# A two-layer decoder kernel: attention scores on half the rows, rotation by a shuffle, and the first half tile's expert loaded in the router stage

### Which function is being tuned?

```python
# layer 0: two softmaxes per head, subtracted
s = jnp.einsum('bqhmd,bkhmd->bhmqk', qblk, k).astype(jnp.float32) * scale
s = jnp.where(kpos[None, :] <= qpos[:, None], s, -jnp.inf)
p = jax.nn.softmax(s, axis=-1)
a = p[:, :, 0] - lam * p[:, :, 1]
# layer 1: a 128-block against itself and the block before it, with a sink in the softmax
s = jnp.einsum('bnqkgd,bnskd->bnkgqs', qb, kb).astype(jnp.float32) * (SWA_HEAD_DIM ** -0.5)
pr = jax.nn.softmax(jnp.concatenate([s, sink], axis=-1), axis=-1)[..., :-1]
o = jnp.einsum('bnkgqs,bnskd->bnqkgd', pr.astype(vb.dtype), vb).reshape(B, S, SWA_QW)
# both: 8 of 64 channels of q and k are rotated against their partners 8 channels on
return jnp.concatenate([x1 * c - x2 * s, x2 * c + x1 * s, rest], axis=-1)
# experts
gu = lax.ragged_dot(xs, w_gate_up, group_sizes)
hid = jax.nn.silu(gu[:, :EXPERT_HIDDEN]) * gu[:, EXPERT_HIDDEN:]
y = lax.ragged_dot(hid, w_down, group_sizes) * flat_w[order][:, None].astype(hid.dtype)
```

### Which lines change?

In both attentions the permutation by matmul is gone. DVE now makes the partner copy itself by `stream_shuffle` within each 32 partitions, so a rotation has four DVE steps: shuffle, times cosine, times sine, add. In the differential attention the keys are kept once, and the two halves' scores are taken from rows 0 to 63 and rows 64 to 127 of Q and K: `scores` issues the two halves' matmuls alternately, and then the two masks.

In the window attention the columns of the query blocks are regrouped, so that each block holds one key head's queries in both halves, and the keys of a key head are needed in both halves: two SBUF-to-SBUF DMAs per j copy them (`double_keys`). `scores` first writes the mask for all four heads (two bf16 matmuls of 512 columns), then four float32 matmuls on 64 rows each. Probabilities are divided by their sums before they are turned, by POOL, in place, 128 x 1024 elements a step (128 x 512 in the first two). `weigh` now has 64 columns of V as weights and 256 columns of turned probabilities moving, and its result comes out turned already, so `turn_out` and DVE's scaling are gone. DVE copies all of the turned probabilities in one instruction; ACT's copy is gone. There are three buffers of probabilities in place of two. PE's order in a step becomes `scores(s+2)`, `weigh(s-1)`, `turn(s)`.

In the router three small DVE instructions behind the running sums count the experts without a half tile before the first one, which is that expert's number; SP reads it and issues the four DMAs of 1 MB into `hT` there, and no longer at the head of the expert stage.

The diff, cut to its core:

```diff
+partner = [i + 8 if i < 8 else i - 8 if i < 16 else i for i in range(32)]
...
-        def swap_halves():
-            for n in range(2):
-                ins = nc.tensor.matmul(C[:, 512 * n:512 * n + 512], rot[:],
-                                       raw[:, 512 * n:512 * n + 512], start=True, stop=True)
-            ins.then_inc(swapped, 1)
...
+            pe.wait_ge(exped, j * 16 + 2 * n)
+            for f in range(0, w, 512):
+                f1 = min(w, f + 512)
+                for m in range(2):
+                    half = slice(64 * m, 64 * m + 64)
+                    nc.tensor.matmul((A, B)[m][:, f:f1], qk[half, 0, n * P:(n + 1) * P],
+                                     qk[half, 1, f:f1], start=True, stop=f1 != w)
             for m in range(2):
-                pair = (A, B)[m]
-                pe.wait_ge(exped, j * 16 + 2 * (n - 1) + m + 1)
-                for f in range(0, w, 512):
-                    f1 = min(w, f + 512)
-                    nc.tensor.matmul(pair[:, f:f1], qk[:, 0, n * P:(n + 1) * P],
-                                     Kz[m][:, f:f1], start=True, stop=f1 != w)
-                nc.tensor.matmul(pair[:, w - P:w], ident_b[:], mask_b[:, 1, :],
+                nc.tensor.matmul((A, B)[m][:, w - P:w], ident_b[:], mask_b[:, 1, :],
                                  start=False, stop=True).then_inc(scored, 1)
...
-            for t, parts in enumerate([[(qk[:, 0, :], 0, P)], [(Kz[0], 0, 64), (Kz[1], 64, 128)]]):
+            for t, turned in ((0, tmp[:, :]), (1, qk[:, 2, :])):
+                at = j * 8 + 4 * t
                 dve.wait_ge(raw_done, j * 2 + t + 1)
+                dve.wait_ge(o_turned, j * 2)
+                dve.sem_inc(passed, 1)
+                nc.vector.stream_shuffle(turned, raw[:, :], partner).then_inc(rope_step, 1)
                 dve.wait_ge(scored, j * 16)
-                for dst, lo, hi in parts:
-                    ins = nc.vector.tensor_tensor(dst[lo:hi, :], raw[lo:hi, :], rope[lo:hi, 0, :], ALU.mult)
-                ins.then_inc(rope_step, 1)
-                dve.wait_ge(rope_step, j * 6 + 3 * t)
-                dve.wait_ge(o_turned, j * 2)
-                dve.wait_ge(swapped, j * 2 + t + 1)
-                nc.vector.tensor_tensor(tmp[:, :], C, rope[:, 1, :], ALU.mult).then_inc(rope_step, 1)
-                dve.wait_ge(rope_step, j * 6 + 3 * t + 2)
-                for dst, lo, hi in parts:
-                    ins = nc.vector.tensor_tensor(dst[lo:hi, :], dst[lo:hi, :], tmp[lo:hi, :], ALU.add)
-                ins.then_inc(rope_step, 1)
+                nc.vector.tensor_tensor(qk[:, t, :], raw[:, :], rope[:, 0, :], ALU.mult).then_inc(rope_step, 1)
+                dve.wait_ge(rope_step, at + 1)
+                nc.vector.tensor_tensor(turned, turned, rope[:, 1, :], ALU.mult).then_inc(rope_step, 1)
+                dve.wait_ge(rope_step, at + 3)
+                nc.vector.tensor_tensor(qk[:, t, :], qk[:, t, :], turned, ALU.add).then_inc(rope_step, 1)
...
+        def double_keys(j):
+            sp.wait_ge(rope_step, j * 20 + 20)
+            sp.dma_start(Kd[0][64:128, :], Kd[0][0:64, :]).then_inc(k_doubled, 16)
+            sp.dma_start(Kd[1][0:64, :], Kd[1][64:128, :]).then_inc(k_doubled, 16)
...
+            for u in range(2):
+                nc.tensor.matmul(SC[s % 2][:, 2 * u:2 * u + 2, 0:w], ident_b[:],
+                                 mask.unsqueeze(1).broadcast_to([P, 2, w]), start=True, stop=False)
+            for t in range(2):
+                for u in range(2):
+                    half = slice(64 * u, 64 * u + 64)
+                    ins = nc.tensor.matmul(SC[s % 2][:, 2 * u + t, 0:w],
+                                           Q[2 * g + t][half, n * P:(n + 1) * P],
+                                           Kd[g][half, k0:k0 + w], start=False, stop=(t == 1))
+            ins.then_inc(scored, 1)
...
+        def turn(j, s):
+            pe.wait_ge(normed, at(j, s))
+            pe.wait_ge(copied, at(j, s - 1))
...
+                    ins = nc.tensor.matmul(oT[s % 2][64 * v:64 * v + 64, 0:256],
                                            vv[:, n - nb + 1 + b, 64 * g:64 * g + 64],
+                                           pT_by_half[:, v, :, b * P:(b + 1) * P],
...
+            pe.wait_ge(k_doubled, j * 32)
             scores(j, 0)
             pe.wait_ge(v_added, j + 1)
             scores(j, 1)
             for s in range(NS):
-                turn(j, s)
                 if s + 2 < NS:
                     scores(j, s + 2)
                 if s:
-                    turn_out(j, s - 1)
-                weigh(j, s)
-            turn_out(j, NS - 1)
+                    weigh(j, s - 1)
+                turn(j, s)
+            weigh(j, NS - 1)
...
+                pool.wait_ge(inverted, at(j, s))
+                nc.gpsimd.tensor_tensor(PR[s % 3][:, :, 0:w], PR[s % 3][:, :, 0:w],
+                                        rsum[:, i, :].unsqueeze(2).broadcast_to([P, 4, w]),
+                                        ALU.mult).then_inc(normed, 1)
...
-                dve.wait_ge(turned1, at(j, s))
-                dve.wait_ge(weighed, at(j, s - 1))
-                nc.vector.tensor_copy(pT[:, 2:4, 0:w], cT[:, 2:4, 0:w]).then_inc(copied1, 1)
                 if s + 2 < NS:
                     maxima(j, s + 2)
-                dve.wait_ge(weighed, at(j, s))
-                dve.wait_ge(inverted, at(j, s))
-                dve.wait_ge(o_turned, at(j, s - 2))
-                nc.vector.tensor_tensor(osb[i].rearrange("p (r e) -> p r e", r=4),
-                                        pO[:, 0:256].rearrange("p (r e) -> p r e", r=4),
-                                        rsum[:, i, :].unsqueeze(2).broadcast_to([P, 4, 64]),
-                                        ALU.mult).then_inc(scaled, 1)
+                dve.wait_ge(turned, at(j, s))
+                dve.wait_ge(weighed, at(j, s - 1))
+                nc.vector.tensor_copy(pT[:, :, 0:w], cT[:, :, 0:w]).then_inc(copied, 1)
...
+        sp.wait_ge(lt, 2)
+        sp.wait_ge(fh, 1)
+        e = sp.value_load(first_half_e[0:1, 0:1], min_val=0, max_val=NE - 1)
+        for c in range(4):
+            sp.dma_start(hT[:, 2 * c:2 * c + 2, :], gate_up_rows(l, e, c)).then_inc(gus_loaded[l][c], 16)
...
+        then(nc.vector.tensor_scalar(none_yet, upto[:, 1, :], 1.0, None, ALU.is_lt))
+        then(nc.vector.tensor_reduce(first_e, none_yet, AX, ALU.add))
+        nc.vector.tensor_scalar(first_half_e[:], first_e, float(NE - 1), None, ALU.min).then_inc(fh, 1)
...
-        e = expert(SLOTS)
-        for c in range(4):
-            sp.dma_start(gu_s[:, 2 * c:2 * c + 2, :], gate_up_rows(l, e, c)).then_inc(w_gus[c], 16)
```

More of the change, by code:

```diff
@@ L584, in _ @@
                         pe.wait_ge(raw_done, j * 2 + 1)
-                        swap_halves()
                         pe.wait_ge(w_loaded[W_V], j * 16)
@@ L843, in window_attention @@
             pT = probT[:, :].rearrange("p (r w) -> p r w", r=4)
+            pT_by_half = probT[:, :].rearrange("p (u v w) -> p v u w", u=2, v=2)
+            oT = [pO, pU]
+            partner = [i + 8 if i < 8 else i - 8 if i < 16 else i for i in range(32)]
             def width(s):
@@ L875, in project @@
                         ins.then_inc(product[b], 1)
-                    def swap_halves(j, t):
-                        pe.wait_ge(raw_done, j * 5 + t + 1)
-                        pe.wait_ge(rope_step, j * 15 + 3 * t - 1)
-                        for n in range(2):
-                            ins = nc.tensor.matmul(C[:, 512 * n:512 * n + 512], rot[:],
-                                                   raw[:, 512 * n:512 * n + 512], start=True, stop=True)
-                        ins.then_inc(swapped, 1)
@@ L918, in weigh @@
+                        pe.wait_ge(o_stored, at(j, s - 2))
+                        for b in range(nb):
+                            for v in range(2):
+                                ins = nc.tensor.matmul(oT[s % 2][64 * v:64 * v + 64, 0:256],
                                                        vv[:, n - nb + 1 + b, 64 * g:64 * g + 64],
+                                                       pT_by_half[:, v, :, b * P:(b + 1) * P],
                                                        start=(b == 0), stop=(b == nb - 1))
@@ L931, in _ @@
                         pe.wait_ge(exped, j * NS)
-                        pe.wait_ge(copied1, j * NS)
-                        pe.wait_ge(copied0, j * NS)
-                        project(j, 0)
-                        project(j, 1)
-                        for b in range(2, V_):
-                            swap_halves(j, b - 2)
+                        pe.wait_ge(copied, j * NS)
+                        for b in range(V_):
                             project(j, b)
-                        swap_halves(j, 3)
@@ L942, in _ @@
                         for n in range(NB):
-                            if n == NB // 2:
-                                swap_halves(j, K_)
                             for k in range(KD):
```

(12 more changed lines are left out.)

129 lines of the change are left out of this document (53 added, 76 removed).

### Where does the old version spend its time?

One profiled execution on the slowest core, in us unless ns is written; L12 is line 12 of the kernel. 1 busy time (PEld: TensorE's weight loads), 2 busy tenths in 40 slices (PEclk: granted clock), 3 DMA queues, 4 the chain that ended last, 5 costly groups with the idle time before them and its releaser, 6 DMA issues. The chain is left out here.

```text
span 2876.7 us, 29302 instructions
## 1 busy us (share of the span) xinstructions
PE 2606.7 (91%) x10360; PEld 1423.6 (49%) x10360; DVE 791.1 (27%) x1422; ACT 428.6 (15%) x1035; POOL 161.1 (6%) x231
## 2 busy tenths in 40 slices
PE   6999999999994999999994999999997599999993
PEld 4667676644642444444432584764463244444441
DVE  3334252422235111111105251443224411111114
ACT  2122121201310000000001051330121000000001
POOL 0000000000000000000004000000000000000003
PEclk9999999999996999999996999999998699999996
DMA  5010101104225999999984102010003599999996
GB/s 198 23 30 15 37 16 64 36 0 173 89 88 185 400 400 404 403 403 403 403 318 146 31 9 72 10 37 0 30 11 139 193 398 403 403 404 402 403 402 236
DMA packets 203987, 562.20 MB, mean 195 GB/s; under 512 B 33040, under 2 KB 70800, under 8 KB 203792
## 3 DMA queue, kind: packets, MB, share of 16 engines
q1 hardware_dynamic: 181888, 492.59, 44.8%
q0 software_dynamic: 12000, 42.74, 4.2%
q10 hardware_dynamic: 10032, 25.96, 2.3%
HBM read 506.19 MB, written 55.05 MB: 195 GB/s over the span
## 5 line engine op out<-in xcount | busy, mean ns | idle before, releaser
L1661 PE MATMUL pair<-W,yT 128*128 128x512 f32 x1056 | 466.0, 600 | 0.0
L397 PE MATMUL pair<-W,yT 128*128 128x512 f32 x768 | 337.8, 597 | 7.1 <-PEq L92 4.6
L1661 PEld LDWEIGHTS pair<-W,yT 128*128 128x128 f32 x1056 | 199.5, 191 | 241.5 <-issue 239.2
L1674 PE MATMUL pO<-hT,yT 128*64 128x512 f32 x1056 | 235.6, 599 | 12.9 <-ACT yT L1767 11.9
L397 PEld LDWEIGHTS pair<-W,yT 128*128 128x128 f32 x768 | 144.9, 192 | 180.3 <-issue 177.5
L1703 PE MATMUL pair<-W,yT 128*128 128x512 f32 x528 | 232.3, 593 | 0.0
L535 PE MATMUL pU<-hT,W 128*128 128x256 f32 x768 | 174.7, 380 | 6.2 <-ACT raw L626 3.1
L535 PEld LDWEIGHTS pU<-hT,W 128*128 128x128 f32 x768 | 142.5, 190 | 29.3 <-issue 7.3
L1703 PEld LDWEIGHTS pair<-W,yT 128*128 128x128 f32 x528 | 97.7, 190 | 112.1 <-issue 112.1
L1674 PEld LDWEIGHTS pO<-hT,yT 128*64 128x64 f32 x1056 | 75.7, 137 | 151.6 <-issue 151.6
L1808 DVE TENSOR_TENSOR tmp<-probT,pair 128x512 f32<-128x512 f32 x33 | 22.7, 688 | 460.7 <-ACT probT L1746 460.7
(11 more groups left out here) (249 smaller groups left out, 2673.2 us busy)
## 6 DMA issues: line engine op xcount, KB each, us to landing
W<-in_moe_w_gate_up_dram SPq DMA_DIRECT2D x132, 1024.0 KB, 13.4
hT<-in_moe_w_gate_up_dram SPq DMA_DIRECT2D x132, 1024.0 KB, 16.8
W<-in_moe_w_down_dram SPq DMA_DIRECT2D x66, 1024.0 KB
yT<-in_moe_w_down_dram SPq DMA_DIRECT2D x66, 1024.0 KB, 13.7
y_rows<-prob ACTq DMA_DIRECT2D x33, 512.0 KB, 6.7
y_rows<-qk SPq DMA_DIRECT2D x31, 512.0 KB, 14.4
W<-in_hyb_w_in_dram SPq DMA_DIRECT2D x24, 512.0 KB, 3.7
y_rows<-yT ACTq DMA_DIRECT2D x66, 128.0 KB, 6.3
```

The lines of the kernel that those rows point to most:

```text
L397: ins = nc.tensor.matmul((A, B)[c % 2][:, 512 * h:512 * h + 512], yT[:, k, c * P:(c + 1) * P], w_out[:, k, 512 * h:512 * h + 512], start=( ...
L1661: ins = nc.tensor.matmul(A[:, 512 * h:512 * h + 512], xt_l[:, k, :], gu_l[:, k, 512 * h:512 * h + 512], start=(k == 0), stop=(k == KD - 1))
L1674: ins = nc.tensor.matmul(pO[HS * (1 - h):HS * (1 - h) + HS, :], xt_s[:, k, :], gu_s[:, k, 512 * h:512 * h + 512], start=(k == 0), stop=(k ...
```

### What were the times without the change?

| | us |
|---|---|
| median of 3 runs | 2879.64 |
| lowest and highest | 2878.17, 2880.61 |
| the profiled execution, its own time | 2878.55 |
| its span in the profile | 2876.70 |
| PE busy in the span | 2606.7 (91%) |
| DVE, ACT, POOL busy | 791.1, 428.6, 161.1 |
| granted clock of PE, mean | 0.955 |

### What was predicted before the run?

PE was taken as the bound, busy 91% of the span. Differential attention -37.8, window attention -0.4 and experts -5.7 gave -43.9 us on 2878.55, so 2834.7, as a median 2836 us; range 2796 to 2864.

### What happened to the run time?

| us | before | after |
|---|---|---|
| median of the runs compared (4 each) | 2880.12 | 2815.32 |
| lowest and highest | 2878.17, 2883.01 | 2808.17, 2816.93 |
| the profiled execution | 2878.55 | 2808.17 |
| its span | 2876.70 | 2806.1 |

What follows compares the result with a forecast made beforehand.

Steps and rivals of the forecast that it cites:

- the forecast's own case: Whole kernel: the main case, 2836 us, with its own range of 2822 to 2848 us, chance 0.52.
- T: Window attention: duration of POOL's product per step, taken as 2.4 us, ends 0.95 and 2.85; the step is 2.83 + T.
- The clock term: Window attention: a third of the 28 middle steps slowed by PE's half clock, +9 us.
- Permutations: Differential attention: two permutations per head, four heads, 1.72 us each, leave PE's program, 13.8 us off.
- Scores: Differential attention: score matmuls on the two row halves run at the same time, 29.2 us off, bounds 0 and 29.2.
- New waits: Differential attention: PE waits for the softmax in wide steps where it did not before, 1.3 us per head, +5.2 us.
- Experts: Expert stage: the first gather runs alone, 6.8 us off both layers; three small DVE instructions add 1.1; together -5.7 us.
- What was costed at nothing: Both attentions: shuffles hidden under projections; window attention: doubled keys' path of 12.2 us covered by a 14.4 us V product.
- No overlap: Rival, differential and window attention: matmuls on the two row halves do not run at the same time; 2860 us, chance 0.12.
- The slow POOL: Rival, window attention: the loop over POOL outweighs all gains, from T = 4.0 us; 2895 us at 4.5, chance 0.06.
- The low clock: Rival, window attention: PE's clock stays low through all window steps, 28 x 1.0 in place of 9; 2855 us, chance 0.15.
- The fast POOL: Rival, window attention: POOL's product takes DVE's 1.22 us, the step 4.05, no clock term; 2794 us, chance 0.15.

Runs made afterwards that it cites:

- experiment 1: The changed kernel with a second POOL product of the same size (by ones) in every window attention step: 2882.29 us, ratio to before 1.0005.
- experiment 2: The changed kernel with DVE's sum and reciprocal of window step s+1 moved ahead of its copy of step s: 2779.19 us, ratio to before 0.9636.
- experiment 3: The changed kernel with differential attention's scores issued one row half after the other, each with its mask: 2849.47 us, ratio to before 0.9885.
- Experiment 4: The changed kernel with the 4 MB load asked for at the head of the expert stage again: 2825.33 us, ratio to before 0.9801.
- experiment 7: The changed kernel with every shuffle done twice into the same place, in both attentions: 2814.71 us, ratio to before 0.9768.
- experiment 6: The changed kernel with the reciprocal moved ahead of the copy and POOL's product done twice, in window attention: 2809.24 us, ratio to before 0.9749.

### Why the prediction came out as it did

The direction, the time (2815 in 2796 to 2864) and most mechanisms were right. The gain was 21 us larger than forecast, and window attention, 24.5 us better in the traces, is all of that. The measured time lies in the range but not in the 2822 to 2848 of the forecast's own case: only the width of the range, drawn to take in the rivals, reaches it.

**The step that failed: T, and with it the clock, in window attention.** The prediction wrote the step as 2.83 + T and this is what the trace has, to 0.06 us: 2.83 + 1.90 = 4.73 against 4.67. Experiments 1 and 2 show that it is a loop and not a coincidence. But T was mis-sized. From a memset of 0.95 us I built two candidates, two passes (1.9) and three (2.85), and took the middle, which is neither; the first was right. That is 28 x (5.23 - 4.67) = 15.7 us. "All that PE saves in these steps is waited away" was wrong for the same reason. The page that I weighed, the Trainium skill (GPSIMD Engine Reference, Performance versus the Vector engine), gave an estimate of 2.25 us from its figure for twice the width; the trace has 1.90, and 1.04 at half the width, so here the measurement decides: half of the page's figure is too high for this product.

The clock term, +9 us for a third of the steps at 1.2 GHz, hardly happened: no middle step is longer than 4.67 us; only at the stage's end the clock fell for 13.7 us, and the last step and the stage behind it (+2.1 us) show it. I drew the term from the earlier trace rows, where PE is busy 46% of the time, and carried it to steps that I counted as 58% busy, 3.03 of 5.23 us. Both numbers were off: the step is 4.67 us, and PE's own work in it is 3.53 (experiment 2, where nothing waits), because masks and scores take 1.59 us and not 1.29, the product with V 1.01 and not 0.86. The trace has PE busy 77% of the step. What steps of 58% would have done no run shows; those of experiment 1, at 54%, lost 0.87 us in ten of 26. Two terms that hang on one unknown were added as if each were known. Window attention: projections -18.0 (forecast -17.2), steps, ends and clock together -6.9 (forecast +16.8), in all -24.9.

**Differential attention: right sum, two errors that cancel in part.** Permutations: from the end of the key projection to the first scores 25.6 us became 22.1, four times 3.5 = -14.0 (forecast -13.8). Scores: by their durations and those of the transposes ahead of them, 5.73 us less a head, -22.9 in all (forecast -29.2). If the changes between 128 and 64 rows take 8.6 of it back, the overlap of all widths is some -31.5; the 8.6 are the drains that the prediction named beside the page's rule (the Trainium skill, TensorEngine Tiling (Array Packing), Key Properties) and left without a value. The trace agrees with the rule, and experiment 3 gives it a number. New waits: 0.59, 0.33 and 0.08 us in the three widest steps, 1.0 a head, less 0.23 of an old wait that went: +3.1 (forecast +5.2; 0.6, 0.4, 0 and 0.3). Together -33.8; of the 2 us left some 1.3 are the clock: two of the four projections of Q and K took 29.0 us in place of 27.5 before, and one took 29.2 after.

**Experts: right.** The gather came in 4.57 us (forecast 4.9), and the three added DVE instructions took back some 0.6 per layer: -3.1 and -3.5. Experiment 4 shows the cause.

**What was costed at nothing was nothing.** Shuffles (experiment 7), and the doubled keys: their path was 1593.9 to 1607.3, and PE went from V to the scores at 1608.2 without a wait. But only 0.9 us were to spare there (and 0.6 in the second j), where the prediction had 2.

**The rivals.** No overlap: in differential attention it costs 34 us (experiment 3), where that rival had 24, without the drains. The slow POOL: at T = 3.87 the time is 2882 (experiment 1), and the rival was to decide from 4.0. The low clock is the second half of that experiment. The fast POOL did not come about; opening the loop did what it would have done.

### What carries over to other kernels?

When an engine is put into a chain, ask first whether the chain closes on itself within one step; if so, its whole latency counts, and an instruction moved ahead of another (here a reciprocal ahead of a copy) is worth more than the matmuls saved (36 us against 21). An unknown duration should be taken at one of the values that a mechanism gives, not between two, and what hangs on it (waits, clock) moved with it. Matmuls on 64 rows pay only in neighbouring pairs, and each time that PE goes to 64 rows and back costs it some 0.27 us.

### What was not expected of the hardware?

A small DVE instruction with two operands in SBUF (128 x 4) is held while POOL's product runs, until that instruction ends. Over the window stage before and after, by shape:

```profile
L1015 DVE TENSOR_TENSOR nmax<-nmax,sinks 128x4 f32<-128x4 f32 x32 | 5.2, 163 | 1.6 <-DVE nmax L1011 0.4
```

```profile
L993 DVE TENSOR_TENSOR nmax<-nmax,sinks 128x4 f32<-128x4 f32 x32 | 17.9, 558 | 1.6 <-DVE nmax L989 0.4
```

(That is L1015 before, and the same instruction after.) The reductions and copies of 128 x 1024 from PSUM, up to 1.2 us of them beside POOL, did not grow. The reciprocal, which has one operand, never started while a product ran, so these traces do not say whether it would be held. The Trainium skill (SBUF — State Buffer, SBUF: two separate sides) states it as a rule: a pair of ports is shared by the two engines and locked for a whole instruction, by a DVE operation with two SBUF inputs or by POOL's, whichever is first. The traces agree for POOL being first, with the numbers above. In the changed kernel the hold cost nothing, as it lay beside the loop; in experiment 6 it set the step, 4.45 us against an estimated 4.27. POOL's own product was 1.89 to 1.90 us in every kernel: it is DVE that gives way.
